# Two elementwise steps of a gated linear attention moved from GpSimd to VectorE, and the low rank gate input on four column quarters of TensorE

## What was changed

`centre` and `q_decayed` run on VectorE: `centre` right after each scan and ahead of `ends`, `q_decayed` right ahead of each `k_decayed`. Their semaphores are renamed. In branch B the two 64 partition halves of q follow one another without a semaphore between them. The low rank weights are padded with zeros to 32 columns; the eight matmuls over the channels go in turn to column quarters 0 to 3, each quarter adding up two of them; ScalarE copies all 128 partitions, and `wup`, padded and repeated four times, adds the quarters up in the matmul that follows.

```diff
-            def centre(j, e):                       # on GpSimd
-                pool.wait_ge(v_sc, j + 1)
-                pool.tensor_tensor(out=lf[e]..., in0=c4, in1=c4[:, :, 63:64].to_broadcast([128, 4, 128]), op=ALU.subtract).then_inc(g_d, 1)
-            def q_decayed(j, s, b, e): ...          # on GpSimd
-                if hh < 8:
-                    centre(j0, 0)
-                    centre(j0 + 1, 1)
-                    state_in(G1)
-                    q_decayed(j0, s, 2 * i, 0)
-                    q_decayed(j0 + 1, s, 2 * i + 1, 1)
-                else:
-                    centre(j0, 0)
-                    state_in(G1)
-                    q_decayed(j0, s, i, 0)
+                state_in(G1)
...
+            def centre(j, e):                       # on VectorE
+                dve.wait_ge(v_sc, j + 1)
+                c4 = cE[e].rearrange("p (t i) -> p t i", t=4)
+                dve.tensor_tensor(out=lf[e].rearrange("p (t i) -> p t i", t=4), in0=c4,
+                                  in1=c4[:, :, 63:64].to_broadcast([128, 4, 128]), op=ALU.subtract).then_inc(v_d, 1)
+            def q_decayed(j, s, b, e):
+                dve.wait_ge(a_E, j + 1)
+                if s >= 2:
+                    dve.wait_ge(p_o, 4 * (s - 1))
+                if s < 4:
+                    dve.tensor_tensor(out=qT[s % 2][:, b, :], in0=qs[e], in1=cE[e], op=ALU.mult).then_inc(v_qT, 1)
+                else:
+                    dve.wait_ge(g_qz, min(s - 3, 2))
+                    dve.tensor_tensor(out=qT[s % 2][0:64, 2 * b, :], in0=qs[e][0:64, :], in1=cE[e][0:64, :], op=ALU.mult)
+                    dve.tensor_tensor(out=qT[s % 2][64:128, 2 * b + 1, :], in0=qs[e][64:128, :],
+                                      in1=cE[e][64:128, :], op=ALU.mult).then_inc(v_qT, 1)
...
                 scan(j0, 0)
+                centre(j0, 0)
                 ends(j0, s, 2 * i if hh < 8 else i, 0)
                 if hh < 8:
                     scan(j0 + 1, 1)
+                    centre(j0 + 1, 1)
                     ends(j0 + 1, s, 2 * i + 1, 1)
...
                 if hh < 8:
+                    q_decayed(j0, s, 2 * i, 0)
                     k_decayed(j0, s, 2 * i, 0)
+                    q_decayed(j0 + 1, s, 2 * i + 1, 1)
                     k_decayed(j0 + 1, s, 2 * i + 1, 1)
                 else:
+                    q_decayed(j0, s, i, 0)
                     k_decayed(j0, s, i, 0)
...
-                act.activation(out=aT[0:16, :], in_=bankf(bank)[0:16, :], func=AF.Copy).then_inc(a_aT, 1)
+                act.activation(out=aT, in_=bankf(bank), func=AF.Copy).then_inc(a_aT, 1)
...
-                        mm_acc(bankf(bk[2])[0:16, :], [(WBa[:, k, :], hT[s - 4][:, k, :]) for k in range(8)]).then_inc(p_a, 1)
+                        for k in range(8):
+                            q = slice(32 * (k % 4), 32 * (k % 4) + 32)
+                            ins = pe.matmul(bankf(bk[2])[q, :], lhsT=WBa[:, k, :], rhs=hT[s - 4][:, k, :], start=(k < 4),
+                                            stop=(k >= 4), skip_group_check=True)
+                        ins.then_inc(p_a, 1)
...
-                    pe.matmul(bankf(bk[2]), lhsT=wup[0:16, i * 128:(i + 1) * 128], rhs=aT[0:16, :], start=True,
+                    pe.matmul(bankf(bk[2]), lhsT=wup[:, i * 128:(i + 1) * 128], rhs=aT, start=True,
                               stop=True).then_inc(p_z, 1)
```

More of the change, by code:

```diff
@@ L49, in build_nc @@
     wA_d = din("w_A", [128, 16384])
-    wB_d = din("w_B", [128, 12416])
+    wB_d = din("w_B", [128, 12544])
     wz_d = din("w_z", [128, 16384])
@@ L55, in build_nc @@
     wg_d = din("w_g", [128, 8192])
-    wup_d = din("w_up", [16, 256])
+    wup_d = din("w_up", [128, 256])
     vecs_d = din("vecs", [128, 26])
@@ L108, in build_nc @@
         WBg = at("WBg", BY + 16384, [4, 8, 128], BF16)
-        WBa = at("WBa", BY + 24576, [8, 16], BF16)
         Wza = at("Wza", BX, [8, 8, 128], BF16)
@@ L182, in build_nc @@
         sm_lbl, gpre, hna, hnb, bgl = vecs[:, 0:8], vecs[:, 8:16], vecs[:, 16:20], vecs[:, 20:24], vecs[:, 24:26]
+        WBa = at("WBa", so, [8, 32], BF16)
         sty = [small["sty0"], small["sty1"]]
@@ L210, in build_nc @@
             sem(n) for n in ("a_q", "a_f", "a_aT", "a_ez", "a_ln", "a_E", "a_N", "a_dec", "a_g")]
-        g_qz, g_qh = sem("g_qz"), sem("g_qh")
-        v_sc, v_kT, v_cs, g_d, g_qT, v_rr, v_dl = [sem(n) for n in ("v_sc", "v_kT", "v_cs", "g_d", "g_qT", "v_rr", "v_dl")]
+        g_qz = sem("g_qz")
+        v_sc, v_kT, v_cs, v_d, v_qT, v_rr, v_dl = [sem(n) for n in ("v_sc", "v_kT", "v_cs", "v_d", "v_qT", "v_rr", "v_dl")]
         p_v, p_kt, p_sc, p_o, p_st, p_ss = [sem(n) for n in ("p_v", "p_kt", "p_sc", "p_o", "p_st", "p_ss")]
@@ L301, in _ @@
                                in_=wA_d[:, 8192 + 2048 * h:8192 + 2048 * (h + 1)]).then_inc(d_wgt[h], 16)
-            pool.dma_start(out=wup[0:16, :], in_=wup_d).then_inc(d_wup, 16)
-            def centre(j, e):
-                pool.wait_ge(v_sc, j + 1)
[L307 to L316, removed]
-                else:
[L318 to L325, removed]
+            pool.dma_start(out=wup, in_=wup_d).then_inc(d_wup, 16)
             def state_in(G):
@@ L357, in scaled_rows @@
                     pool.wait_ge(v_kT, 16)
-                    pool.wait_ge(g_qT, 16)
+                    pool.wait_ge(v_qT, 16)
                 o_, sc = (Wa[:, k, :], hna2[:, k:k + 1]) if k < 4 else (Wb[:, k - 4, :], hnb[:, k - 4:k - 3])
@@ L377, in _ @@
             pool.dma_start(out=WAv.rearrange("p a b -> p (a b)"), in_=wA_d[:, 12288:16384]).then_inc(d_wv, 16)
[L378 to L381, removed]
             for p in range(0, 14):
@@ L389, in _ @@
                     pool.wait_ge(v_hT, 32)
-                    pool.dma_start(out=WBa.rearrange("p a b -> p (a b)"), in_=wB_d[:, 12288:12416]).then_inc(d_wba, 16)
+                    pool.dma_start(out=WBa.rearrange("p a b -> p (a b)"), in_=wB_d[:, 12288:12544]).then_inc(d_wba, 16)
                     pool.dma_start(out=WBqk.rearrange("p a b c -> p (a b c)"), in_=wB_d[:, 4096:8192]).then_inc(d_wbqk, 16)
@@ L505, in gates_A @@
                 if j >= 4:
-                    act.wait_ge(g_qT, j - 1)
+                    act.wait_ge(v_qT, j - 1)
                 act.activation(out=qs[e], in_=bankf(bq), func=AF.Silu).then_inc(a_q, 1)
@@ L521, in decays_A @@
             def decays_A(j, e, b):
-                act.wait_ge(g_d, j + 1)
+                act.wait_ge(v_d, j + 1)
                 act.wait_ge(v_cs, j + 1)
@@ L531, in low_rank @@
                     act.wait_ge(p_z, 2 * (s - 4))
-                act.activation(out=aT[0:16, :], in_=bankf(bank)[0:16, :], func=AF.Copy).then_inc(a_aT, 1)
+                act.activation(out=aT, in_=bankf(bank), func=AF.Copy).then_inc(a_aT, 1)
             def q_k_B(j, bq, bk):
                 act.wait_ge(p_q, j + 1)
-                act.wait_ge(g_qT, j)
+                act.wait_ge(v_qT, j)
                 act.activation(out=qs[0], in_=bankf(bq), func=AF.Copy).then_inc(a_q, 1)
@@ L685, in sum_gates @@
                     act.wait_ge(v_kT, 24)
-                    act.wait_ge(g_qT, 24)
+                    act.wait_ge(v_qT, 24)
                 act.activation(out=ta[n % 2], in_=bankf(unit_bank(n, 0)), func=AF.Sigmoid).then_inc(a_za, 1)
@@ L842, in scan @@
                     if j >= 4:
-                        dve.wait_ge(g_qT, j - 1)
+                        dve.wait_ge(v_qT, j - 1)
                 else:
-                    dve.wait_ge(g_qT, j)
+                    dve.wait_ge(v_qT, j)
                 dve.tensor_tensor_scan(out=cE[e], data0=mask01, data1=lf[e], initial=0.0, op0=ALU.mult,
                                        op1=ALU.add).then_inc(v_sc, 1)
+            def centre(j, e):
[14 more added lines that the diff above has]
+                                      in1=cE[e][64:128, :], op=ALU.mult).then_inc(v_qT, 1)
             def k_decayed(j, s, b, e):
@@ L926, in _ @@
                 scan(j, (j + 2) % 4)
+                centre(j, (j + 2) % 4)
                 ends(j, 0, j, (j + 2) % 4)
@@ L930, in _ @@
             for j in range(4):
+                q_decayed(j, 0, j, (j + 2) % 4)
                 k_decayed(j, 0, j, (j + 2) % 4)
@@ L1156, in scores @@
                 t0 = tt * 128
-                pe.wait_ge(g_qT, slice_blocks_done(S))
+                pe.wait_ge(v_qT, slice_blocks_done(S))
                 if G >= 1:
@@ L1522, in make_in_maps @@
                                  blocks(w[:, b0 + 256:b0 + 512]), blocks(w[:, b0 + 1024:b0 + 1536]),
-                                 rows(w[:, b0 + 1536:b0 + 1552])], axis=1)),
+                                 rows(np.pad(w[:, b0 + 1536:b0 + 1552], ((0, 0), (0, 16))))], axis=1)),
         "w_z": f(np.concatenate([blocks(w[:, z0:z0 + 1024]), blocks(w[:, z0 + 1024:z0 + 2048])], axis=1)),
@@ L1529, in make_in_maps @@
         "w_g": f(rows(np.asarray(w_ple_gate)[0])),
-        "w_up": f(np.asarray(w_gla_up)[0]),
```

(1 more changed line is left out.)

## The computation

```python
h = rms_norm(x, norm_pre)
qA, fA, iA, gA, qB, kB, vB, gB, aB, zA, zB = split(h @ w_in)
forget = lb + (1 - lb) * sigmoid(fA)                                   # branch A
o_a = gla_chunked(silu(qA) * 128**-0.5, 1 - forget, iA, log(forget))   # 4 heads of 128
log_alpha = log_sigmoid(aB @ w_gla_up + b_gla) / 16                    # branch B, aB has 16 columns
o_b = gla_chunked(qB * 64**-0.5, kB, vB, log_alpha)                    # 4 heads, keys of 64
# gla_chunked, by chunk: b = cumsum(log_g)
#   o = (q exp(b)) S + [causal (q exp(b)) (k exp(-b))^T] v
#   S = exp(b_last) S + (k exp(b_last - b))^T v
o_a, o_b = head_rms_norm(o_a) * silu(gA), head_rms_norm(o_b) * silu(gB)
y = (sigmoid(zA) * (o_a @ w_branch_a) + sigmoid(zB) * (o_b @ w_branch_b)) @ w_out
x = x + rms_norm(y, norm_post)
out = x + sigmoid(x @ w_ple_gate) * rms_norm(p @ w_ple, norm_ple)
```

## The kernel as it stood

| before | |
|---|---|
| time, median of 3 runs | 646.02 us (644.59 to 646.52) |
| the profiled execution, its own time | 644.49 us |
| its span on the slowest core | 642.9 us (cores 638.5 to 642.9) |
| busy: TensorE, VectorE, ScalarE, GpSimd | 577.1, 354.8, 362.7, 252.1 us |
| 100 to 147 us: TensorE, VectorE, ScalarE, GpSimd busy | 40.8, 39.4, 33.3, 22.9 of 47 us, TensorE's clock 0.96 |
| 170 to 192 us (branch A's decays, p = 5) | 18.6, 14.8, 13.7, 10.8 of 22 us, clock 0.91 |
| 225 to 257 us (branch B's decays) | 30.6, 19.4, 24.5, 22.9 of 32 us, clock 1.00 |
| 288 to 319 us (branch B's decays) | 29.7, 18.3, 23.3, 17.6 of 31 us, clock 1.00 |

### Its profile

One profiled execution on the slowest core, in us unless ns is written; L12 is line 12 of the kernel. 1 busy time (PEld: TensorE's weight loads), 2 busy tenths in 40 slices (PEclk: granted clock), 3 DMA queues, 4 the chain that ended last, 5 costly groups with the idle time before them and its releaser, 6 DMA issues.

```text
span 642.9 us, 11022 instructions; the slowest of 8 cores (638.5 to 642.9 us)
## 1 busy us (share of the span) xinstructions
PE 577.1 (90%) x3040; PEld 267.8 (42%) x3100; DVE 354.8 (55%) x589; ACT 362.7 (56%) x601; POOL 252.1 (39%) x240
## 2 busy tenths in 40 slices
PE   2857778897879999999999998999999999999896
PEld 0313334443434444444444443444444444444443
DVE  0339587796865756565633333435454444545476
ACT  5334878765675878777744254444444445444464
POOL 3004246346634577575543143332332334242200
PEclk9978779998898999999999999999999999999999
DMA  6997010003800049520083083111211021121033
GB/s 164 149 233 255 9 43 25 1 1 50 149 1 2 2 65 167 164 66 2 2 126 71 35 156 87 51 67 67 83 65 67 25 59 67 67 99 66 1 115 116
DMA packets 13050, 48.84 MB, mean 76 GB/s; under 512 B 1840, under 2 KB 1984, under 8 KB 11456
## 3 DMA queue, kind: packets, MB, share of 16 engines
q0 software_dynamic: 3632, 17.38, 16.8%
q1 hardware_dynamic: 9360, 30.75, 14.2%
HBM read 57.11 MB, written 8.39 MB: 102 GB/s over the span
## 4 chain that ended last, share of the span: by engine, by line
PE 65%; DVE 11%; DMA 8%; issue 7%; ACT 5%; POOL 2%; DVEq 1%; SPq 0%; ACTq 0%; POOLq 0%
PE bank L1090 45%; PE bank L1121 13%; DVE cE L846 3%; DMA xC<-x 3%; DMA xT<-xT 3%; DMA WAq<-w_A 2%; DVE hT L810 2%; PE bank L1178 1%; DVE Gst L893 1%; ACT hT L490 1%; PE bank L1322 1%; PE bank L1138 1%; PE bank L1164 1%; PE bank L1184 1%; DVE tg L1046 1%
## 5 line engine op out<-in xcount | busy, mean ns | idle before, releaser
L373 POOL TENSOR_TENSOR ypT<-ta,tb 128x512 bf16<-128x512 f32 x32 | 40.6, 1268 | 85.9 <-DVE tb L975 85.9
L308 POOL TENSOR_TENSOR lf<-cE 128x512 f32<-128x512 f32 x24 | 25.1, 1046 | 105.0 <-DVE cE L846 105.0
L972 DVE TENSOR_TENSOR ta<-ta,bank 128x512 f32<-128x512 f32 x32 | 22.0, 687 | 72.4 <-PE bank L1090 67.5
L1090 PE MATMUL bank<-hT,Wzb 128*128 128x512 bf16 x251 | 60.2, 379 | 0.3
L1090 PE MATMUL bank<-hT,Wza 128*128 128x512 bf16 x251 | 59.9, 379 | 0.5 <-issue 0.3
L1090 PE MATMUL bank<-Wout,ypT 128*128 128x512 bf16 x251 | 57.6, 379 | 1.9 <-POOL ypT L373 1.6
L1090 PE MATMUL bank<-Wg,x1T 128*128 128x512 bf16 x247 | 57.1, 379 | 1.2 <-ACT x1T L752 0.7
L456 POOL TENSOR_TENSOR sty<-sty,nhalf 128x1 f32<-128x1 f32 x16 | 8.8, 550 | 88.1 <-DVE sty L1005 88.1
L870 DVE COPY kt<-bank 128x512 bf16<-128x512 bf16 (+1 forms) x31 | 10.9, 353 | 51.6 <-PE bank L1149 51.6
L1090 PEld LDWEIGHTS bank<-Wout,ypT 128*128 128x128 bf16 x256 | 24.8, 98 | 31.6 <-issue 2.4
L713 ACT ACTIVATE junk_y<-bank 128x512 bf16<-128x512 f32 x32 | 19.1, 597 | 33.4 <-PE bank L1090 33.0
(11 more groups left out here) (150 smaller groups left out, 1264.3 us busy)
## 6 DMA issues: line engine op xcount, KB each, us to landing
xT<-xT SPq DMA_DIRECT2D x16, 512.0 KB, 9.3
xC<-x SPq DMA_DIRECT2D x16, 512.0 KB, 4.0
out<-yo SPq DMA_DIRECT2D x12, 512.0 KB, 2.9
stage<-w_ab SPq DMA_DIRECT2D x8, 512.0 KB, 4.4
Wza<-w_z POOLq DMA_DIRECT2D x2, 1024.0 KB, 17.7
Wzb<-w_z POOLq DMA_DIRECT2D x2, 1024.0 KB, 24.1
Wout<-w_out POOLq DMA_DIRECT2D x2, 1024.0 KB, 14.2
Wg<-w_g POOLq DMA_DIRECT2D x2, 1024.0 KB, 18.9
```

The costliest lines, as they stand in the source:

```text
L308: pool.tensor_tensor(out=lf[e].rearrange("p (t i) -> p t i", t=4), in0=c4, in1=c4[:, :, 63:64].to_broadcast([128, 4, 128]), op=ALU.subtrac ...
L373: pool.tensor_tensor(out=ypT[s % 2][:, fb, :], in0=ta[n % 2], in1=tb[n % 2], op=ALU.add).then_inc(g_yp, 1)
L972: dve.tensor_tensor(out=ta[n % 2], in0=ta[n % 2], in1=bankf(unit_bank(n, 2)), op=ALU.mult).then_inc(v_ya, 1)
L1090: ins = pe.matmul(out, lhsT=l, rhs=r, start=(i == 0), stop=(i == n - 1))
```

## On the chip

Change in run time: -1.2%.

| | before | after |
|---|---|---|
| time, median | 645.31 us (643.89 to 646.52, 4 runs) | 638.63 us (634.71 to 638.87, 4 runs) |
| ratio | | 0.9881, 95% interval 0.9859 to 0.9902 |
| the profiled execution, its own time | 644.49 us | 638.87 us |
| its span on the slowest core | 642.9 us | 637.2 us |
| busy: TensorE, VectorE, ScalarE, GpSimd | 577.1, 354.8, 362.7, 252.1 us | 578.4, 373.3, 359.8, 184.4 us |

The kernel became faster by 1.2%, some 7.7 us by the ratio and 6.7 by the medians; 638.0 us had been forecast. Medians are taken over all runs of a kernel, while ratios leave out the few runs in a second, slower state of the chip. VectorE took over 24 centrings and 24 products of q, which had kept GpSimd busy for 68 us (252.1 less 184.4), yet its own busy time rose by only 18.5 us.

What follows compares the result with a forecast made beforehand. The prediction took TensorE to be held by waits for VectorE in branch A and its own nearly full path in branch B. Gains of 2 + 1 + 5 = 8 us gave 638.0 us, between 633.0 and 642.5.

Steps and rivals of the forecast that it cites:

- 2 us from the centring in branch A: Six steps of branch A: each scan's group 0.15 us shorter, 0.3 us a step, about 2 us in all.
- 1 us from it in branch B: Eight steps of branch B: centring on VectorE saves 0.15 us each, about 1 us where TensorE still waits there.
- A group of scan, centring and copy: VectorE in branch A: centring and small copy together take 0.9 instead of 1.05 us, so each group shortens by 0.15 us.
- The low rank term: TensorE's own path in branch B: eight matmuls on column quarters save 1.2 us, four times, about 5 us.
- off the path: Decayed q on VectorE behind the copy of v: adds 0.68 (A) or 1.36 us (B), next consumer some microseconds off.
- GpSimd's products for the normed outputs: On GpSimd: they come earlier and can hit the decayed q and k, off the path in most steps.
- The way to the other side: VectorE delivers qT, kT, gated outputs late in 14 steps, 0.8 us a step beyond matmul gain: 652 us; slower had chance 0.04.

## Looking back

### Why the prediction was right

The time fell by 1.2%, 638.63 us measured where 638.0 had been forecast, but the terms were not those of the forecast, and their errors cancelled. That the sum came out within 1 us is luck. The forecast had 2 us from the centring in branch A, 1 us from it in branch B and 5 us from the low rank matmuls; the centring alone measured 5.2 us, and taking the column quarters out of the changed kernel cost 3.1 (a ratio of 0.9929 instead of 0.9881).

**The main cause is the centring.** With the centring alone on VectorE, the decayed q on GpSimd as before and the low rank matmuls in one column quarter, the kernel took 640.77 us (ratio 0.9920, 0.9890 to 0.9949), about 5.2 of the 7.7 us. The mechanism was named rightly: GpSimd's centring and VectorE's copy of 8 columns excluded each other, the copy took 1.05 us beside it and 0.17 after. The kernel before shows the same without any change. On its eight cores 134 copies began while a centring ran, and each ended 0.02 to 0.03 us after that centring; the 58 others took 0.17 to 0.27 us, and where the centring began just behind such a copy, the next scan was held up in its place (2.00 us instead of 1.22):

```profile
99.54 0.17 DVE L818 COPY cs<-cE 128x8 f32<-128x8 f32 x1
...
99.58 1.05 POOL L308 TENSOR_TENSOR lf<-cE 128x512 f32<-128x512 f32 x1 [10.96 <-DVE cE L846]
...
99.71 2.00 DVE L846 TENSOR_TENSOR_SCAN cE<-mask01s,lf 128x512 f32<-128x512 f32 x1
```

The Trainium skill states the same in "SBUF — State Buffer", section "SBUF: two separate sides": the port pair that VectorE and GpSimd share is an exclusive lock, held for a whole instruction. This trace agrees, in 1.05 us of copy beside 1.05 us of centring.

**Its size was too small, at two steps of the argument.** A group of scan, centring and copy was to become 0.15 us shorter; it became 0.35 (2.35 to 2.00 us from scan to scan). From the start of the centring to the next scan it is 0.68 us, where 0.9 had been estimated and 0.96 had passed before from the start of the copy. And the sum counted only the wait of TensorE for the copy of v, which holds up the second outputs of a step. TensorE's clock was left out: behind that wait of 2.34 us it had fallen to 1.2 GHz and eight matmuls took 3.51 us; behind 1.66 us it stayed at 2.4 GHz and they took 1.89. From the copy of v for tile 8 to that for tile 10 the kernel gained 2.17 us, where 0.3 had been forecast for a step; some 1.7 us of it are the clock's, since on the one core of the kernel before whose clock did not fall there the stretch took 19.44 us, beside 21.12 in the median before and 18.95 after. The forecast had 2 us for all of branch A's steps; with the centring alone they gained 5.9 us from tile 2 to tile 12 (107.92 to 102.07, sums of the medians over the cores, with the low rank matmuls as slow as before). In branch B it had 1 us, and the centring alone gave 0.1 to 0.3 us in three of the six stretches from tile 12 to tile 24 and nothing in the others, since there TensorE hardly waited for the copy of v (0.4 us in all from 200 to 390 us in the kernel before).

**The low rank term was right in its place and not in the total.** Eight matmuls on four column quarters were to save 1.2 us a slice, and in three of the four slices the next projection now starts 0.55 instead of 1.82 us after the first of them; with the same 32 columns in one quarter it is 1.82 again. But the quarters alone, with nothing moved, gave 643.61 us beside 645.22, a ratio of 0.9972: the faster branch B overtook the load of the branch weights, GpSimd waited 3.84 us for it, and TensorE 2.57 us for the decayed state behind that. With GpSimd's scaling of those weights one step of the loop later the quarters alone took 640.26 us (0.9903). The forecast treated TensorE's own path as the only one that sets the end; a load that had just been in time was the next one.

**The decayed q was not off the path in all steps.** The product of q was to lie on VectorE where the next consumer is microseconds off, at 0.68 us in branch A and 1.36 in branch B, and to spare the decayed key its wait. In branch B, `q_decayed` and `k_decayed` now stand on VectorE ahead of the gated output of the second tile; ScalarE's square waits for that, its copies of q and k come later, and TensorE waits for the copy of k before it projects v. GpSimd's products for the normed outputs (`oTa`) collide with it too, as the forecast said: the two halves of q take 1.63 and 1.67 us here. The timeline after:

```profile
203.41 2.94 POOL L325 TENSOR_TENSOR oTa<-u,rstd 128x512 bf16<-128x512 f32 x2
203.58 1.63 DVE L829 TENSOR_TENSOR qT<-qs,cE 64x512 bf16<-64x512 f32 x1
...
205.23 1.67 DVE L830 TENSOR_TENSOR qT<-qs,cE 64x512 bf16<-64x512 f32 x1
206.93 0.69 DVE L841 TENSOR_TENSOR kT<-tf,lf 128x512 bf16<-128x512 f32 x1
207.53 0.68 DVE L887 TENSOR_TENSOR u<-bank,Gt 128x512 f32<-128x512 f32 x1
...
208.37 0.60 ACT L542 ACTIVATE sqo<-bank 128x512 bf16<-128x512 f32 x1 [3.09 <-DVE u L887]
...
209.34 0.60 ACT L505 ACTIVATE tf<-bank 128x512 f32<-128x512 f32 x1
...
210.19 1.89 PE L1081 MATMUL bank<-WAv,hT 128*128 128x512 bf16 x8 [0.70 <-ACT tf L505]
```

The longest waits of TensorE after that the kernel before did not have, from 200 to 380 us (total, times, longest):

```profile
PE bank L1081 <- ACT tf L505: 1.9, 3, 0.7
PE bank L1140 <- DVE kT L841: 1.7, 1, 1.7
...
PE bank L1270 <- ACT aT L497: 0.9, 1, 0.9
```

Each of the three stretches with a wait for ScalarE's copy of k (tiles 12 to 14, 16 to 18, 20 to 22) is 0.4 us longer than before, and the hand over to the output stages, where the last decayed key comes late, about 1 us. Against that q gave two things that had not been counted: the first four blocks are done 1.9 us earlier, where with the centring alone they were 0.7 us later (GpSimd's products of q then hold up the centring on VectorE); and a GpSimd without q scales the branch weights earlier, so that the quarters keep their gain: the fourth scaling begins 0.9 to 3.0 us before the copy of v for tile 20 on the eight cores, where with q back on GpSimd it began 0.5 to 3.0 us after it, and from tile 20 to 22 it is 14.39 us instead of 17.80. In total this is nothing: with q back on GpSimd the kernel took 637.75 us, a ratio of 0.9892 beside 0.9881 with overlapping intervals.

**The way to the other side** (VectorE late with everything, 652 us) did not come. VectorE's busy time rose by 18.5 us, about half of the 38 that had been feared, though the moved operations took more than that: 53.0 us added up (16.6 for the centring, 36.4 for q, medians over the cores). Its old operations became shorter, as GpSimd holds them up less: the small copies fell from 18.3 to 4.0 us in all, the decayed keys of branch A from 23.9 to 14.1, the scans from 32.6 to 29.3.

What stays open: the centring alone and the quarters with later scaling gave 5.2 and 6.3 us; a kernel with both was not run, so it is not shown how much of the two together can be kept. Nor is it shown what makes the clock fall. In the stretch from tile 8 to 10 it fell behind a wait of 2.33 to 2.43 us on 19 of 24 cores (the three kernels with the centring on GpSimd) and not on the other five, and behind a wait of 1.65 to 1.75 us on none of 32 (the four kernels with the centring on VectorE). So a longer wait goes with the fall without settling it, and no run changed the wait alone.

### What to carry to other kernels

Before an elementwise operation is moved off GpSimd, look at what VectorE does while it runs: rows of equal length that start together on both engines mean that VectorE pays for it already, and the same row where it started first shows how much. When TensorE gets faster, list the loads and side operations that had just been in time, above all what stands behind a wait for a load in an engine's list; one of them can take half of the gain. And a wait that ends in half speed matmuls is worth more than its length: read the granted clock behind it.

### What the runs showed of the hardware

- Matmuls with 32 columns on four column quarters ran side by side even though each quarter adds up two of them in one bank: eight matmuls of 512 columns took 0.55 us to the next projection, and 1.82 in one quarter, 3.3 times as long. "TensorEngine Tiling (Array Packing)" of the Trainium skill, section "Theoretical Speedup", gives up to 4 times for a dimension of at most 32; this trace agrees, with 3.3.
- The exclusion works both ways and goes by who starts first. In the kernel before, the decayed key of branch B took 0.68 us when it began 0.02 us ahead of GpSimd's second half of q, and that half then took 1.79 us instead of the usual 1.54; on the eight cores 24 keys came first, and 24 halves took 1.77 to 1.79 us. Where GpSimd began first, the key of branch B took up to 1.64 us. A key that came first, between the two halves:

```profile
254.27 1.26 POOL L319 TENSOR_TENSOR qT<-qs,cE 64x512 bf16<-64x512 f32 x1
...
255.65 0.68 DVE L857 TENSOR_TENSOR kT<-tf,lf 128x512 bf16<-128x512 f32 x1
255.67 1.79 POOL L323 TENSOR_TENSOR qT<-qs,cE 64x512 bf16<-64x512 f32 x1
```

- Operations of VectorE with one input in PSUM were not held up: on the eight cores of the kernel before, 128 gated outputs began beside a running operation of GpSimd, and all took 0.68 to 0.69 us. One of them, beside the second half of q:

```profile
226.25 1.54 POOL L323 TENSOR_TENSOR qT<-qs,cE 64x512 bf16<-64x512 f32 x1
...
226.82 0.69 DVE L903 TENSOR_TENSOR u<-bank,Gt 128x512 f32<-128x512 f32 x1 [0.16 <-ACT Gt L570]
```
